# Head sums of the second projection: one fp32 product, or two one-pass products of a split square

### Which function is being tuned?

```python
u = _rmsnorm(x, norm_g) @ w_in                       # (t, 1024) @ (1024, 2048)
q, gate = jnp.split(u, 2, axis=-1)
q = _rmsnorm(q.reshape(bsz, t, N_HEADS, HEAD_DIM), q_norm)   # 16 heads of 64
```

### Which lines change?

Each square is split. ScalarE copies it to a one-pass high part, GpSimd subtracts that from the square and leaves the remainder in the square's own place, and TensorE adds two one-pass products with `head_ones`. GpSimd's remainders of the weights, until now one run of subtractions, are put between the new ones by block. The two new tensors lie in space that was a gap and in the square's own.

```diff
@@ project_memory
-                    b(f"{tag}_gap", [P, 2 * D])
+                    b(f"{tag}_gap0", [P, 680])
+                    m.q2_hi = b(f"{tag}_q2_hi", [P, 2, PT], F32R)
+                    b(f"{tag}_gap1", [P, 664])
                     m.q = b(f"{tag}_q", [P, 4, PT])
-                    m.q2 = b(f"{tag}_q2", [P, 2, PT])
+                    with ExitStack() as raw:
+                        m.q2 = tensors(raw)(f"{tag}_q2", [P, 2, PT])
+                    m.q2_lo = b(f"{tag}_q2_lo", [P, 2, PT], F32R)
                     m.qstd = b(f"{tag}_qstd", [P, PT])
...
@@ project_scalar
                             nc.scalar.activation(m.q2[:, j % 2, :], m.q[:, j % 4, :], ACT.Square)\
                               .then_inc(m.q2_done, 1)
+                            eng.wait_ge(m.q2_done, NB * t + j + 1)
+                            nc.scalar.activation(m.q2_hi[:, j % 2, :], m.q2[:, j % 2, :], ACT.Copy)\
+                              .then_inc(m.q2_high, 1)
...
@@ project_tensor, head_sum
-                eng.wait_ge(m.q2_done, NB * t + q + 1)
+                eng.wait_ge(m.q2_low, NB * t + q + 1)
                 need(eng, m.qstd_done, NB * t + q - 1)
-                nc.tensor.matmul(bank[5 + q % 2][:, 0:PT], head_ones[:, :], m.q2[:, q % 2, :], start=True, stop=True)\
+                nc.tensor.matmul(bank[5 + q % 2][:, 0:PT], head_ones[:, :].bitcast(F32R), m.q2_hi[:, q % 2, :],
+                                 start=True, stop=False)
+                nc.tensor.matmul(bank[5 + q % 2][:, 0:PT], head_ones[:, :].bitcast(F32R), m.q2_lo[:, q % 2, :],
+                                 start=False, stop=True)\
                   .then_inc(m.qms_done, 1)
...
+        def project_gpsimd(eng, m):
+            def body(s, par):
+                t = s - 1
+                for j in range(2 * NB):
+                    if isinstance(s, int) and s == 1 and j + 2 < 2 * NB:
+                        low_part(eng, nc.gpsimd, m.unit + j + 2)
+                    if j < NB:
+                        eng.wait_ge(m.q2_high, NB * t + j + 1)
+                        nc.gpsimd.tensor_tensor(m.q2_lo[:, j % 2, :], m.q2[:, j % 2, :],
+                                                m.q2_hi[:, j % 2, :].bitcast(F32), ALU.subtract).then_inc(m.q2_low, 1)
+                    if isinstance(s, int) and s == PN and j >= 3 and next_unit(m, j - 3) is not None:
+                        low_part(eng, nc.gpsimd, next_unit(m, j - 3))
+
+            body(1, 1)
+            with eng.Fori(0, (PN - 2) // 2) as i:
+                body(i * 2 + 2, 0)
+                body(i * 2 + 3, 1)
+            body(PN, PN % 2)
...
@@ block.gpsimd
-            low_units(eng, U_B1 + 2, UNITS)
+            project_gpsimd(eng, b1)
```

More of the change, by code:

```diff
@@ L208, in project_memory @@
             if heads:
-                m.q2_done = sem(f"{tag}_q2_done")
+                m.q2_done, m.q2_high, m.q2_low = (sem(f"{tag}_q2_{k}") for k in ("done", "high", "low"))
                 m.qms_done = sem(f"{tag}_qms_done")
```

### What did one profiled run look like?

How to read it: one execution, slowest core, us unless ns; L and a number is a source line. 1 busy time by engine, 2 the same in 40 slices (tenths; PEclk the granted TensorE clock), 3 DMA queues, 4 the chain that set the end, 5 groups by cost and what they waited for, 6 DMA issues and landing times.

```text
span 1551.0 us, 31708 instructions
## 1 busy us (share of the span) xinstructions
PE 1495.9 (96%) x10752; PEld 1427.5 (92%) x10752; DVE 1103.8 (71%) x2244; ACT 734.6 (47%) x1627; POOL 250.0 (16%) x192
## 2 busy tenths in 40 slices
PE   7999999999799999999999999999987999999998
PEld 7999999999799999998899999999975888888888
DVE  7985765758898888897867483755647777777771
ACT  5432322348877777762343342433345444444440
POOL 0000000002444444440530000000321111111110
PEclk9999999999899999999999999999988999999999
DMA  7542432357655555556332121212432444433312
GB/s 244 172 154 90 136 126 102 126 166 226 204 160 157 168 163 157 178 169 206 108 84 68 66 66 56 88 46 89 148 108 71 118 118 115 114 88 95 104 43 81
DMA packets 195500, 193.04 MB, mean 124 GB/s; under 512 B 59696, under 2 KB 188464, under 8 KB 195376
## 3 DMA queue, kind: packets, MB, share of 16 engines
q1 hardware_dynamic: 183248, 182.05, 38.1%
q10 hardware_dynamic: 12128, 9.39, 1.8%
HBM read 119.98 MB, written 71.66 MB: 124 GB/s over the span
## 4 chain that ended last, share of the span: by engine, by line
PE 63%; DVE 4%; ACT 2%; DMA 2%; issue 2%; SPq 0%; ACTq 0%; POOL 0%; DVEq 0%
PE s_banks L721 23%; PE bank L1573 11%; PE bank L1298 10%; PE s_banks L1266 5%; PE s_banks L1510 3%; PE bank L1281 2%; PE bank L1525 2%; PE bank L1555 2%; PE bank L705 2%; PE bank L1559 1%; ACT m_p L1753 1%; DMA x_dram<-r_x 1%; DVE m_nmax L1620 1%; PE bank L1528 1%; DMA sgb_dram<-b_out 1%
## 5 line engine op out<-in xcount | busy, mean ns | idle before, releaser
L1753 ACT ACTIVATE m_p<-s_banks,m_nm 128x192 f32<-128x192 f32 (+2 forms) x264 | 106.3, 415 | 180.8 <-DVE m_nm L1624 180.7
L1573 PE MATMUL bank<-m_y_hi,w_hi_a 128*128 128x256 f32 (+1 forms) x512 | 150.3, 294 | 0.6 <-DVE m_out L1684 0.6
L1573 PE MATMUL bank<-m_y_lo,w_hi_a 128*128 128x256 f32 (+1 forms) x512 | 145.6, 284 | 0.0
L1573 PE MATMUL bank<-m_y_hi,w_lo_a 128*128 128x256 f32 (+1 forms) x512 | 145.5, 284 | 0.0
L721 PE MATMUL s_banks<-b_hi,w_hi_a 128*128 128x352 f32 x384 | 131.3, 342 | 0.0
L721 PE MATMUL s_banks<-b_hi,w_lo_a 128*128 128x352 f32 x384 | 123.9, 323 | 0.0
L721 PE MATMUL s_banks<-b_lo,w_hi_a 128*128 128x352 f32 x384 | 123.8, 322 | 0.0
L590 DVE RECIPROCAL b_qstd<-b_qstd 128x352 f32<-128x352 f32 x48 | 112.6, 2346 | 7.1 <-ACT b_qstd L526 4.8
L721 PE MATMUL s_banks<-b_hi,w_hi_b 128*128 128x352 f32 x336 | 115.7, 344 | 0.0
L721 PE MATMUL bank<-a_hi,w_hi_b 128*128 128x352 f32 x336 | 108.7, 323 | 2.6 <-DVE a_out L631 2.6
L539 ACT ACTIVATE a_out_hi<-a_out 128x352 fp32r<-128x352 f32 (+1 forms) x48 | 23.9, 497 | 183.2 <-DVE a_out L679 183.2
(11 more groups left out here) (207 smaller groups left out, 4692.8 us busy)
## 6 DMA issues: line engine op xcount, KB each, us to landing
w_raw_a<-weights_dram SPq DMA_DIRECT2D x31, 512.0 KB, 4.9
w_raw_b<-weights_dram SPq DMA_DIRECT2D x20, 512.0 KB, 4.7
sga_dram<-a_out SPq DMA_DIRECT2D x48, 176.0 KB, 1.9
r_xc_hi<-xc_hi_dram SPq DMA_DIRECT2D x32, 264.0 KB, 3.0
r_xc_lo<-xc_lo_dram SPq DMA_DIRECT2D x32, 264.0 KB, 3.3
r_xc<-xc_dram SPq DMA_DIRECT2D x32, 264.0 KB, 3.8
r_sg<-sga_dram SPq DMA_DIRECT2D x32, 264.0 KB, 3.5
r_x<-xT_dram SPq DMA_DIRECT2D x64, 132.0 KB, 2.1
```

Of the source, the lines that this page charges most:

```text
L1573: mm = nc.tensor.matmul(out_bank(ts, blk)[:, 0:width], w[pw][:, kt * P:(kt + 1) * P], (m.y_hi, m.y_lo)[px][tp][:, kt, 0:width], start=(n = ...
L1753: nc.scalar.activation(m.p[:, q, k, v0:192], s_banks[:, 2 * q + e, bp * 192 + v0:(bp + 1) * 192], ACT.Exp, bias=m.nm[:, q, k:k + 1], accum ...
```

### How fast was the old version?

| what | value |
|---|---|
| time, median of 3 runs | 1554.57 us (1553.36 to 1554.69) |
| profiled execution, time / span | 1552.85 us / 1551.0 us |
| granted TensorE clock, mean | 0.989 |
| busy: TensorE, VectorE, ScalarE, GpSimd | 96%, 71%, 47%, 16% |
| ScalarE square of a query block (L513) | 497 ns, x48 |
| VectorE evacuation of a query block (L631) | 523 ns, x48 |
| VectorE remainder of an input block (L403) | 577 ns, x40 |
| VectorE addition of input squares (L416) | 517 ns, x35 |

### Faster or slower?

About level: a run takes 0.2% more time than it did.

| | before | after |
|---|---|---|
| time, median (20 runs each) | 1554.12 us | 1557.05 us (1553.18 to 1560.83) |
| ratio after / before | | 1.002, 95% interval 1.0013 to 1.0027 |
| profiled execution, time / span | 1552.85 / 1551.0 us | 1555.48 / 1553.7 us |
| TensorE busy; mean granted clock | 1495.9 us; 0.989 | 1485.7 us; 0.986 |
| VectorE, ScalarE, GpSimd busy | 1103.8, 734.6, 250.0 us | 1114.6, 757.5, 295.8 us |

The kernel became 0.2% slower. TensorE is busy for 10 us less and the span is still 2.7 us longer.

The account below looks back on a forecast made before the run. TensorE was taken to bound the changed stretch: 48 head sums at 0.27 us save 13 us, less 1 us for held-up VectorE operations, from 1554.12 us to 1542.5 us, range 1539.5 to 1549 us.

Parts of the forecast that it names:

- two one-pass products save 0.27 us per head sum: TensorE, second projection: the fp32 product costs 0.59 us, two one-pass products 0.32 us, so 0.27 us goes per head sum.
- 13 us, all of it on the path: Second projection, 48 head sums in 6 tiles: 13 us saved in full, because TensorE hardly waits in this stage.
- the operands of the head sums would be there, two blocks behind: Head sums come over 8 us after their block's projection; evacuation, square, copy and subtraction take about 3 us.
- the square's subtraction would fall under VectorE's reciprocal: GpSimd's 48 subtractions, estimated at 0.9 us each, should fall mostly under VectorE's reciprocal of 2.35 us.
- The products' mean of 617 ns against the usual 526: VectorE's products in the second projection: the mean shows a few operations held up; 1 us taken off the gain.
- The way to a slower kernel that the prediction named: Each subtraction holds VectorE 0.9 us, TensorE waits about 20 us, net loss 7 us, 1561 us; slower by over 0.2%: 0.06.

### Why was the prediction wrong?

The forecast was 1542.5 us, 12 us below the kernel before; the kernel took 1557.05 against 1554.12 us. The main cause: the change moved GpSimd's weight remainders, 2.4 us each, in the first tile of the projection. They now start right behind the new square's remainders, just before VectorE multiplies the query block by the reciprocal. That product reads two tensors from SBUF, and it stood still until GpSimd was done: 2.6 us in place of 0.53. A block with such a product then took 6.27 us on VectorE against 4.1 on TensorE, and the tile 83.5 us in place of 68.5, more than the other five tiles gained (8.5 us). With these remainders cut from 1024 to 64 columns and the rest of the change in place, the tile took 66.2 us and the kernel 1538.0 us, 14.4 below the kernel before.

- That two one-pass products save 0.27 us per head sum was right. From the last start before a head sum to the second after it the time went from 0.91 to 0.63 us, and tiles 3 to 5 became 2.0 to 2.2 us shorter, 8 x 0.27.
- "13 us, all of it on the path" held for tiles 2 to 6 only: together they gave 8.5 us of the 10.8 that their 40 head sums should. With the first tile left as it was before, they gave 10.1, and the kernel took 1543.97 us, 8.5 below the kernel before.
- That the operands of the head sums would be there, two blocks behind, was right but for two waits of 0.2 and 0.8 us, at the first head sum of tiles 1 and 2. With copy and subtraction in place and short weight remainders the first tile was faster than before (66.2 against 68.5 us).
- That the square's subtraction would fall under VectorE's reciprocal was right too: 0.94 us against 2.34, and in tiles 2 to 5 the product takes 0.53 us. The step that failed is the next one: "The products' mean of 617 ns against the usual 526 shows that a few VectorE operations are held up; I take off 1 us for that." The prediction took the 1 us from the mean of 48 products over six tiles, where 3.5 of the 4.4 us of hold lay in tile 1 and the rest in tile 6, and it priced a larger hold for the new subtraction alone. It has no term for the long operations, the weight remainders, though the diff changes when they run. Before, GpSimd did seven of them in one run from 743 to 760.5 us, ahead of the tile's first such product, and five of the next six started within 1 us of a reciprocal's start; products of that tile took 0.97 us in the mean, one of them already 2.61. After, they took 1.84 us in the mean.
- The way to a slower kernel that the prediction named, VectorE held up at each subtraction, was the right mechanism on the wrong operation and with the loss spread over all tiles. That its 1561 us came nearer to the 1557 measured than the forecast is luck.

The sum, by tile 1 of the two traces: TensorE idle 12.0 us in place of 0.9 and an estimated 5.0 us lost at a mean clock of 0.94 where it had been 1.00, less 2.2 us of shorter head sums, make about 14 of the 15.0 us. Not all the idle time ended with the held product: 5.6 us did, in three waits of head sums for the root behind it; 1.7 us ended directly with a weight remainder that had waited its turn behind a square's remainder. The longest single wait, 3.4 us, came near the end of the tile and ended with the evacuation of a bank, when ScalarE and the stores were late too. With the old head sums and the weight remainders merely paced by the squares, the first tile took 74.1 us and the kernel 2.5 us more than before; there the remainder started 1 us earlier in the block and held the product for 0.9 us. With the change and weight remainders of 512 columns the hold was 1 us and the tile 70.6 us. In this tile the loss follows how far GpSimd's operation outlasts the reciprocal. In tile 6, where GpSimd splits the weights of the next projection, one product was held to 2.63 us as well and four for 0.3 to 1.3 us, but VectorE has less to do there, and that tile still became 1.1 us shorter.

The Trainium skill has the rule for it, in "SBUF — State Buffer", section "Who interferes with whom": a VectorE instruction with two SBUF inputs contends with a GpSimd instruction that reads SBUF, and whichever comes first keeps the other out for its whole length. The traces agree for a GpSimd instruction that comes first: the product ended 0.4 us after GpSimd's 2.40 us, while evacuations, which read PSUM and SBUF, took their usual 0.52 us.

### What carries over to other kernels?

When work for one engine is put between that engine's other work, ask what the old work will now run beside: here TensorE waited 1.0 us in all for the new subtraction, and the old one that it pulled along cost one tile 15 us. A mean over a whole stage hides a tile with other work in it; price the first and the last tile by their own rows. The hold stood in the trace of the kernel before: the longest of the 48 products took 2.61 us where 0.53 is usual. An engine at 19% busy can set the pace of a tile if its long operations lock step with the chain that triggers them.

### What did the runs show of the hardware that was not expected?

The hold is by kind of operand, not by engine. In the changed kernel a GpSimd weight remainder ran from 762.11 to 764.52 us, and VectorE worked beside it untouched, until it came to operations with two SBUF inputs; the next remainder ran from 765.37 to 768.05:

```profile
762.11 2.41 POOL L785 TENSOR_TENSOR w_lo_a<-w_raw_a,w_hi_a 128x1024 fp32r<-128x1024 f32 x1
762.27 0.53 DVE L638 TENSOR_TENSOR b_q<-s_banks,b_std 128x352 f32<-128x352 f32 x1 [6.12 <-PE s_banks L731]
762.71 2.34 DVE L597 RECIPROCAL b_qstd<-b_qstd 128x352 f32<-128x352 f32 x1
...
765.37 2.68 POOL L785 TENSOR_TENSOR w_lo_a<-w_raw_a,w_hi_a 128x1024 fp32r<-128x1024 f32 x1
765.72 2.72 DVE L407 SCALAR_TENSOR_TENSOR b_lo<-b_x,vec,b_hi 128x352 fp32r<-128x352 f32 x1
```

The evacuation at 762.27 reads PSUM and one SBUF tensor, the reciprocal one SBUF tensor: both took their usual time. The remainder of the input at 765.72 took 2.72 us for its usual 0.58.

The stalls also cost clock. Two stretches of 5 us of the changed kernel's first tile:

```profile
810.00:815.00 5.00, 1.72 (x11) 1.43 (x10) 2.54 (x4) 2.61 (x5) 2.41 (x1) 0.92 0.31 108
815.00:820.00 5.00, 4.87 (x17) 4.90 (x18) 2.40 (x5) 1.65 (x4) 0.00 (x0) 0.50 0.43 81
```

TensorE was busy for 1.72 of the first 5 us and stood still for 3.4 us up to 815.13. Then it ran 17 matmuls in 5 us at a granted clock of 0.50, the lower level of 1.2 GHz, where 32 to 33 are usual. With a first drop (0.58 from 795 to 797.5 us) this is the clock's part of the tile's loss, the estimated 5.0 us. The Trainium skill, "TensorE: Matmul & The Clock Gate", section "HAM oscillation — how this bites in real kernels", says that TensorE, when it waits between bursts of matmuls, can begin the next burst at the lower clock. The trace agrees at 815 us. Not every stop did this: behind one of 1.89 us before 787.27 the clock was 1.00 (787.5 to 790 us), behind one of 1.84 us before 793.54 came the first drop.
